# A hybrid diffusion backbone on eight cores: the projection's last unit, an exchange ring and a written order are changed

**Profile.** One profiled execution on the slowest core, in us unless ns is written; L12 is line 12 of the kernel. 1 busy time (PEld: TensorE's weight loads), 2 busy tenths in 40 slices (PEclk: granted clock), 3 DMA queues, 4 the chain that ended last, 5 costly groups with the idle time before them and its releaser, 6 DMA issues. The chain is left out here.

```text
span 1431.5 us, 20926 instructions; the slowest of 8 cores (1410.1 to 1431.5 us)
## 1 busy us (share of the span) xinstructions
PE 1257.0 (88%) x7908; PEld 1064.2 (74%) x7908; DVE 896.9 (63%) x1451; ACT 711.0 (50%) x1266; POOL 406.5 (28%) x376
## 2 busy tenths in 40 slices
PE   5498999999999956699999998997978957999996
PEld 1276777777778654487878887886858847999996
DVE  5678468578569481445555655554443866999853
ACT  4563551551451722365757675664655435544541
POOL 4254322322323310021303213130313466223201
PEclk9589999999999988799999999999987989999999
DMA  8540011121111079655676848566542422444560
GB/s 265 174 147 30 31 55 67 38 65 49 52 61 40 6 178 278 188 170 188 187 218 195 256 148 245 192 191 202 162 153 89 155 73 74 148 148 136 163 202 32
DMA packets 125460, 195.17 MB, mean 136 GB/s; under 512 B 16622, under 2 KB 87662, under 8 KB 121710
## 3 DMA queue, kind: packets, MB, share of 16 engines
q1 hardware_dynamic: 116720, 158.63, 36.6%
q10 hardware_dynamic: 8640, 35.20, 7.6%
HBM read 146.63 MB, written 46.96 MB: 135 GB/s over the span
## 5 line engine op out<-in xcount | busy, mean ns | idle before, releaser
L1539 POOL TENSOR_TENSOR early<-early,home 128x512 f32<-128x512 f32 x64 | 86.6, 1357 | 329.8 <-ACT early L1487 329.6
L1805 PE MATMUL tail_banks<-tail_in_hi,tail_w_split 128*128 128x272 f32 (+1 forms) x656 | 148.8, 317 | 0.8 <-POOL tail_w_split L1973 0.8
L987 PE MATMUL in_banks<-xh_rest,in_w_hi 128*128 128x512 f32 (+2 forms) x384 | 137.9, 359 | 0.0
L987 PE MATMUL in_banks<-xl_rest,in_w_hi 128*128 128x512 f32 (+2 forms) x384 | 135.2, 352 | 0.0
L987 PE MATMUL in_banks<-xh_rest,in_w_lo 128*128 128x512 f32 (+2 forms) x384 | 135.2, 352 | 0.0
L446 ACT ACTIVATE padded<-in_banks 128x384 f32<-128x384 f32 (+1 forms) x80 | 33.7, 466 | 173.2 <-PE in_banks L987 76.0
L1805 PEld LDWEIGHTS tail_banks<-tail_in_hi,tail_w_split 128*128 128x128 f32 x656 | 112.6, 189 | 1.1 <-issue 1.0
L1599 DVE TENSOR_TENSOR hy_by_channel<-filter_bank,early 128x512 f32<-128x512 f32 x64 | 44.2, 691 | 108.8 <-PE filter_bank L1380 56.2
L1805 PE MATMUL tail_banks<-tail_in_lo,tail_w_split 128*128 128x272 f32 (+1 forms) x328 | 103.9, 317 | 0.0
L1342 PEld LDWEIGHTS conv_bank<-hy_spectrum,early 128*128 128x128 f32 x512 | 67.3, 205 | 34.2 <-issue 27.9
L2070 DVE SCALAR_TENSOR_TENSOR ffn_hidden<-grid,tail_early,ffn_hidden 128x256 f32<-128x256 f32 x176 | 87.3, 496 | 7.7 <-ACT grid L1935 2.2
(11 more groups left out here) (251 smaller groups left out, 3245.2 us busy)
## 6 DMA issues: line engine op xcount, KB each, us to landing
swap_f_first_dram<-f_sent SPq DMA_DIRECT2D x64, 256.0 KB, 6.1
f_spectrum<-swap_f_first_dram SPq DMA_DIRECT2D x64, 256.0 KB, 6.0
swap_first_dram<-hy_sent SPq DMA_DIRECT2D x64, 256.0 KB, 3.9
hy_spectrum<-swap_first_dram SPq DMA_DIRECT2D x64, 256.0 KB, 4.7
tail_early<-w_up_in SPq DMA_DIRECT2D x29, 512.0 KB, 4.0
in_w_whole<-w_in_in SPq DMA_DIRECT2D x20, 512.0 KB, 4.1
home<-x_rows_in SPq DMA_DIRECT2D x17, 512.0 KB, 8.2
pre_dram<-in_result SPq DMA_DIRECT2D x8, 1088.0 KB, 5.5
```

The lines of the kernel that those rows point to most:

```text
L987: last = pe.matmul(by_tile(out, b), weight[:, u, k], in_block(first, rest, b, k), start=(k == 0 and j == 0), stop=(k == KM - 1 and j == 2))
L1539: nc.gpsimd.tensor_tensor(swapped[:, j % 2], swapped[:, j % 2], f_im[:, 4 * j:4 * j + 4], ALU.mult).then_inc(cross_ready, 1)
L1805: last = pe.matmul(out, weight[:, slot, i], value(k), start=(first and i == 0 and j == 0), stop=(final and i == tiles - 1 and j == 2))
```

**Timings so far.**

| | us |
|---|---|
| median of 3 runs | 1434.92 (1427.84 to 1435.70) |
| the profiled execution, its own time | 1433.35 |
| its span, slowest core (core 2) | 1431.5 |
| spans of the eight cores | 1410.1 to 1431.5 |
| PE busy | 1257.0 (88%) |
| DVE busy | 896.9 (63%) |
| ACT busy | 711.0 (50%) |
| POOL busy | 406.5 (28%) |

**Task.**

```
xn = rms_norm(x) * (1 + scale1) + shift1
proj = xn @ w_in                       # 1024 -> 2560 = 20 units of 128 channels
x_r, y_r, hy_in = split(proj)          # 512, 512, 3 * 512
xc = dwconv1d(x_r, rg_conv_w, rg_conv_b)            # 4 taps
h_f, h_b = rglru(xc, forward), rglru(xc, backward)  # gates, then a linear scan each way
o_r = (h_f + h_b) * gelu(y_r)
v, x1, x2 = split(dwconv1d(hy_in, hy_conv_w, hy_conv_b))   # 3 taps
z = x1 * fft_long_conv(v, filter(0), hy_bias[0])
z = x2 * fft_long_conv(z, filter(1), hy_bias[1])
x = x + gate1 * (concat(rms_norm(o_r), rms_norm(z)) @ w_out)
# then the modulated gated feed-forward with a depthwise convolution, and the last norm
```

**Change tried.** Four parts go together.

1. The last five units are `x y h h o`. The last `h` is computed with its blocks in the order 1, 2, 3, 4, 0. After its first two blocks stand the 24 two-column matmuls of the small unit, and after its last block the small unit's one block. The values that later blocks read lie elsewhere, so loads over the others may begin after two blocks and `beside_window`.
2. The small unit is no more convolved on VectorE. ScalarE copies it (six small copies), makes three scaled copies (514 columns each); GpSimd clears wrapped edges (four small products) and adds them (two adds); SyncE stores. Also the last sum of the two scans and its product with the gate move from VectorE to GpSimd.
3. `hy_sent` has eight slots and serves both exchanges; `f_sent` is gone. A slot is written again once the other exchange's store from it has landed.
4. `START`, `FIRST`, `BOTH`, `LAST` are written anew, and `L0` is cut into three: `L2` (two weights for the modulation), `L1` (gates), `L0` (the 2 MB back table).

```diff
-KINDS = ["xyhoh"] * (CT - 1) + ["xyohh"]
+KINDS = ["xyhoh"] * (CT - 1) + ["xyhho"]
...
-BLOCKS_FIRST = 3
+ROTATED = [1, 2, 3, 4, 0]
+def read_after(count):
+    return (sum(TILE_BLOCKS[ROTATED[count - 1]]) - DIRECT) * TILE_WORDS
...
+        def block_order(n):
+            return ROTATED if n == N_IN - 2 else range(blocks(n))
...
+                def store_last():
+                    sp.wait_ge(last_ready, 6)
+                    for (to, _), at in zip(WINDOW_PARTS, (0, LAST_CTX)):
+                        width = to.stop - to.start
+                        sp.dma_start(d["pre_own"][CT - 1][:, to], tap_parts[1][:, at:at + width]).then_inc(result_stored, 16)
...
-                sp.wait_ge(wb["block_done"], blocks_before(N_IN - 1) + BLOCKS_FIRST)
+                sp.wait_ge(wb["block_done"], blocks_before(N_IN - 2) + 2)
+                sp.wait_ge(beside_done, 1)
                 load_filter_inputs()
                 load_first_turn(["v", "first_table"])
+                sp.wait_ge(wb["block_done"], blocks_before(N_IN - 2) + 3)
+                load_first_turn(["second_table", "ctx_rolled_table", "ctx_back_table"])
                 store_mixed(CT - 1)
                 sp.wait_ge(state_done, 2 * CT)
                 sp.dma_start(d["states"], states[:]).then_inc(states_stored, 16)
-                store(N_IN - 1)
-                sp.wait_ge(wb["block_done"], blocks_before(N_IN))
-                load_first_turn(["second_table", "ctx_rolled_table", "ctx_back_table"])
+                store(N_IN - 2)
+                store_last()
...
+                def last_unit():
+                    channel = 3 * CT + UNITS[N_IN - 1][1]
+                    act.wait_ge(x_gated, NB * CT)
+                    act.wait_ge(beside_done, 1)
+                    for column, to in enumerate((1 + WINDOW_LAT, 0)):
+                        nc.scalar.activation(last_padded[:, to:to + 1], last_beside[:, column:column + 1],
+                                             ACT.Copy).then_inc(last_prepared, 1)
+                    act.wait_ge(wb["block_done"], blocks_before(N_IN))
...
+                    for tap in (0, 2, 1):
+                        at = cw0 + channel * 4 + tap + 1
+                        bias = params[:, cb0 + channel:cb0 + channel + 1] if tap == 1 else 0.0
+                        nc.scalar.activation(tap_parts[tap], last_padded[:, tap:tap + LAST_WIDTH], ACT.Identity,
+                                             bias=bias, scale=params[:, at:at + 1]).then_inc(last_prepared, 1)
...
-                    if direction:
+                    if direction and ct < CT - 1:
...
-                    if UNITS[n][0] != "y":
+                    if UNITS[n][0] != "y" and n < N_IN - 1:
                         convolve(n)
...
+                pool.wait_ge(scanned, 12 * CT)
+                for _, at in WINDOW_PARTS:
+                    last = nc.gpsimd.tensor_tensor(forward_h[:, at], forward_h[:, at], backward_h[:, at], ALU.add)
+                last.then_inc(summed, 1)
...
+                for n, tap in enumerate((0, 2)):
+                    nc.gpsimd.tensor_tensor(tap_parts[1], tap_parts[1], tap_parts[tap], ALU.add).then_inc(last_ready, 1)
...
+                        if n == N_IN - 2 and done == 2:
+                            pe.wait_ge(wb["ready"], N_IN)
+                            pe.wait_ge(gate_done, gate_number(CT, 0, 0, 0) - 2)
+                            beside_window(last_beside, (N_IN - 1) % 2, True)
...
-START = in_order("t0 t1 g0 C1 t2 r0 t3 g1 g2 g3 t4 g4 t5 g5 t6 g6 r1 t7 g7 L0 f0 C4 f1 f2 f3 r2 h0 f4 f5 h1 r3 f6 h2 "
-                 "h3 f7 h4 h5 h6 h7")
+START = in_order("t0 t1 t2 g0 r0 t3 g1 g2 t4 g3 g4 t5 t6 g5 C1 t7 g6 r1 L2 g7 f0 L1 f1 f2 C4 f3 r2 h0 L0 f4 f5 h1 r3 "
+                 "f6 h2 h3 f7 h4 h5 h6 h7")
...
-        sent = sb("hy_sent", [P, 4, 4, P])
+        sent = sb("hy_sent", [P, 8, 4, P])
...
-        f_sent = sb("f_sent", [P, 4, 4, P])
...
+                elif stage == "load_first_gates":
                     load_gates(engine, 0, 0)
+                elif stage == "load_first_late":
                     for c in range(2):
...
-                        sp.wait_ge(sent_done[j % 4], sends_before("first", j, turn, f_turn) * 16 + 16)
+                        sp.wait_ge(sent_done[j], turn * 16 + 16)
...
-                        if sends_before(stage, j, turn, f_turn):
-
-                            act.wait_ge(sent_done[j % 4], sends_before(stage, j, turn, f_turn) * 16)
-                        nc.scalar.activation(sent[:, j % 4].rearrange("p q c -> p (q c)"), bank,
+                        act.wait_ge(f_sent_done[j], turn * 16 + 16)
+                        nc.scalar.activation(sent[:, j].rearrange("p q c -> p (q c)"), bank,
                                              ACT.Copy).then_inc(out[stage], 1)
...
-                        if sends_before(stage, j, turn, f_turn):
-                            act.wait_ge(f_sent_done[j % 4], sends_before(stage, j, turn, f_turn) * 16)
-                        nc.scalar.activation(f_sent[:, j % 4].rearrange("p q c -> p (q c)"), filtered,
+                        if f_turn:
+                            act.wait_ge(sent_done[j], f_turn * 16)
+                        nc.scalar.activation(sent[:, j].rearrange("p q c -> p (q c)"), filtered,
                                              ACT.Copy).then_inc(out[stage], 1)
```

More of the change, by code:

```diff
@@ L319, in first_bank @@
         def first_bank(n):
-            return NB - blocks(n) if UNITS[n][0] == "o" else 0
+            return NB - 2 if UNITS[n][0] == "o" else 0
         def bank_user(n, bank):
@@ L466, in evict @@
                         act.wait_ge(x_ready, x_before(n))
-                    for b in range(blocks(n)):
-                        if n in GATES_IN and b == GATES_IN[n][2] and not ahead:
+                    for done, b in enumerate(block_order(n)):
+                        if n in GATES_IN and done == GATES_IN[n][2] and not ahead:
                             gates(*GATES_IN[n][:2])
@@ L609, in _ @@
                 nc.scalar.activation(y_own[:], y_own[:], ACT.Gelu_apprx_tanh).then_inc(y_ready, 1)
-                for n in range(2, N_IN):
+                for n in range(2, N_IN - 1):
                     evict(n)
@@ L613, in _ @@
                         decays(*GATES_IN[n][:2])
+                last_unit()
             @block.vector
@@ L1193, in hyena @@
                   filter_order.append((stage, j, f_turn)) if stage in ("taps", "f_first", "f_second") else None)
-        def sends_before(stage, j, turn, f_turn):
-            return (f_turn if stage == "f_first" else turn) * 2 + j // 4
         with nc.Block() as block:
```

99 lines of the change are left out of this document (64 added, 35 removed).

**Estimate beforehand.** The prediction took TensorE to bound the turns and DMA transfers the stretch before `h0`; from the profiled 1433.35 us it subtracted 13.6 (`h0`) and 4 (turns), giving 1415.8, predicted as 1416, range 1402 to 1430.

**After the run.** Faster: a run takes 0.9% less time than it did.

The changed kernel takes 1420.39 us (median of 16 executions) where the kernel before takes 1434.36 (median of 16): the ratio of the executions compared is 0.991, 95% interval 0.989 to 0.993. That is 13 us faster; 1416 was predicted, with a range of 1402 to 1430. The comparison leaves disturbed executions out. The profiled execution took 1431.97 us and is the slowest of those compared, so it shows the losses of this change better than its usual time.

The account below looks back on a forecast made before the run.

Parts of the forecast that it names:

- TensorE has two blocks done at 442.9 + 11.4 = 454.3: End of projection: TensorE finishes the last `h`'s first two blocks at 454.3, then idles 7.7 us until 462.0.
- ready at 458.58 + 3.46 = 462.0: End of projection: the convolved `x` that the gates need is ready at 462.0, using 3.46 us from the trace before.
- cover of 3.5 us: Before the barrier: VectorE ends at 528.5, leaving 3.5 us in which GpSimd's new work costs nothing on VectorE.
- The 504.7 of the loads: End of projection: loads begin at about 504.7, 7.7 us earlier, worked back from TensorE's end at 524.9.
- The count of steps up to `g7`: `START`: 19 steps up to `g7` take 19.0 us from the barrier, putting the filter's last copy at 551.0.
- The round trip of 17.6: `START`, filter's last copy to `h0`: 17.6 us, the middle between 12.7 and 22.5, putting `h0` at 568.6.
- 16.0 at 255, 62.7 us: Transfers up to `h0`, limit by bytes: 16.0 MB at 255 GB/s take 62.7 us, from 504.7 to 567.4.
- I take a gain of 4, near to the low end, since the order of the DMAs does not change: The turns: a gain of 4 us, between a gain of 21 and a loss from pairing `s` steps.
- little of 34.2 reaches TensorE: The turns: eight slots remove ScalarE's 34.2 us of ring waits, but little reaches TensorE, whose second step needs the eighth fetch.
- The rival that the paired `s` lose time: The turns: paired `s` steps in `BOTH` make TensorE wait for VectorE, 23.8 us over seven turns; 1444, chance 0.08.
- The rival that only the barrier moves: `START` keeps its 48.3 us from barrier to `h0`; gains only 1.9 us and 2 from the turns; 1429.5, chance 0.14.
- the free exchange: `START`: transfers are no limit, round trips are 12.7 us, `h0` at 563.7, turns gain 10 us; 1405, chance 0.18.

Follow-up runs that it names:

- start late: The changed kernel with the gates' load L1 and modulation weights' load L2 issued behind `h0` in `START`, not ahead of it; 1413.58 us, ratio 0.983 to before.
- ring only: The kernel before with one ring of eight slots for both exchanges, its own projection and orders kept; 1425.64 us, ratio 0.996 to before.
- long convolutions only: The kernel before, its projection kept, with the changed long convolutions (ring of eight, new orders, L0 cut in three); 1411.67 us, ratio 0.989 to before.

**Why the prediction came out as it did, step by step.**

*The end of the projection.* The loads begin at 504.87 (504.7 forecast), the first sigmoid starts at 461.17 (464.6) and the barrier opens at 530.2 (532.0). The times are near, but the way to them was another. TensorE's idle time of 7.7 us did not occur: it is the 0.39 at 458.67. Two steps failed. "TensorE has two blocks done at 442.9 + 11.4 = 454.3": it waited 1.85 us for ScalarE's copy at 445.28, and the two blocks behind it, at a clock of 0.66 from 445 to 450, were done near 458.3. And "ready at 458.58 + 3.46 = 462.0": the convolution of `x` was done at 458.6, 3.4 us earlier. VectorE in the changed kernel, and on core 6 of the kernel before:

```profile
445.58 11.63 DVE L717 SCALAR_TENSOR_TENSOR home<-padded,params,home 128x2048 f32<-128x2048 f32 x6
457.25 1.36 DVE L730 SCALAR_TENSOR_TENSOR home<-wrapped,params,home 128x8 f32<-128x8 f32 x8
```

```profile
446.52 11.51 DVE L672 SCALAR_TENSOR_TENSOR home<-padded,params,home 128x2048 f32<-128x2048 f32 x6
458.06 1.36 DVE L685 SCALAR_TENSOR_TENSOR home<-wrapped,params,home 128x8 f32<-128x8 f32 x8
...
459.26 1.92 POOL L138 TENSOR_TENSOR in_w_hi<-in_w_whole,zero 128x1024 fp32r<-128x1024 f32 x1 [4.03 <-DMA in_w_whole<-w_in_in]
```

On core 2 before, the two groups took 13.23 and 3.46 us, and there a weight split of GpSimd began at 456.13, inside them:

```profile
445.31 13.23 DVE L672 SCALAR_TENSOR_TENSOR home<-padded,params,home 128x2048 f32<-128x2048 f32 x6
...
456.13 2.26 POOL L138 TENSOR_TENSOR in_w_hi<-in_w_whole,zero 128x1024 fp32r<-128x1024 f32 x1 [4.29 <-DMA in_w_whole<-w_in_in]
```

On core 6 before it began at 459.26, behind them, and the same instructions on the same kernel took 11.51 and 1.36. On core 0 it began at 456.08, behind the first group and inside the second: 11.51 and 3.06. In the changed kernel this split isn't there at that time. So the duration I had copied contained a collision that the new order removes.

The Trainium skill (SBUF — State Buffer, "SBUF: two separate sides") says that the two engines' shared ports are held for a whole instruction by whichever starts first. By that rule the trace agrees: cores 0 and 6 are controls for it inside one kernel. The same rule bore on the new last unit, where two more steps failed. Core 2 of the changed kernel, VectorE, GpSimd and SyncE's queue:

```profile
503.75 0.66 DVE L730 SCALAR_TENSOR_TENSOR in_result<-wrapped,params,in_result 128x8 f32<-128x8 f32 x4
...
520.20 6.36 DVE L717 SCALAR_TENSOR_TENSOR in_result<-padded,params,in_result 128x1024 f32<-128x1024 f32 x6
526.60 1.45 DVE L730 SCALAR_TENSOR_TENSOR in_result<-wrapped,params,in_result 128x8 f32<-128x8 f32 x4
...
524.48 3.11 POOL L1001 TENSOR_TENSOR home<-home 128x514 f32<-128x514 f32 x2
...
504.44 0.32 SPq L378 DMA_DIRECT2D pre_dram<-in_result  x1
...
528.07 0.32 SPq L378 DMA_DIRECT2D pre_dram<-in_result  x1
528.44 1.33 SPq L388 DMA_DIRECT2D pre_own_dram<-home  x2
```

The "cover of 3.5 us" wasn't there. TensorE ended at 519.7 and not at 524.9, GpSimd's adds at 527.6 and not at 530.4, and VectorE, at 528.05 (528.5), was the last after all: the store that waits for it goes out at 528.07, the small unit's two behind it. VectorE's last two groups took 6.36 and 1.45 us beside GpSimd's products and adds, where the kernel before took 5.52 and 0.66, so 1.6 us (up to 2.7 was allowed for) that the prediction held to be free stood in front of the barrier.

The 504.7 of the loads was luck. It was worked out back from the end of TensorE that didn't come about; the last two-column matmul was done at 501.4, and the loads then stood in SyncE's queue behind the store of the first `h`, which waited for VectorE until 504.4 (the first of the lines above) and went out at 504.44.

*From the barrier to `h0`.* 36.6 us were forecast, 43.0 came on core 2 and 39.4 on the mean core. The count of steps up to `g7` held: its copy came 18.5 us behind T0 (19.0). The round trip of 17.6 was the miss, 24.5 on this core, still above the upper bound of 22.5. The list of DMAs from 504 to 573.2 says why:

```profile
DMA packets 12808, 16.90 MB, mean 244 GB/s; under 512 B 5269, under 2 KB 10389, under 8 KB 12037
...
swap_f_first_dram<-hy_sent SPq DMA_DIRECT2D x8, 256.0 KB, 9.1
```

16.9 MB at 244 GB/s are 69.3 us, where 16.0 at 255, 62.7 us, were worked out: the 1088 KB store issued at 504.44 falls into the stretch now, and the sum had no term for it. A store took 9.1 us there, not 6.1, and SyncE stood on it. Gain of `h0`: 8.9 us on core 2 and 11.7 on the mean core (580.4 to 568.7), for 13.6. That moving 2.1 MB behind `h0` brings it 8 us forward was shown on *start late*. The Trainium skill (DMA: Bandwidth & Descriptors, "Queues, rings and completion order") has the queues take turns on the engines; that the bulk on ScalarE's queue delays SyncE's fetches agrees with it (11 us for 4.8, above).

*The turns.* "I take a gain of 4, near to the low end, since the order of the DMAs does not change" failed in both halves. The order did change for the bulk: M0 moved ahead by two steps, and met the last fetches of the values. Core 2 of the profile lost 7.6 us of its gain behind `h0`, with 23.0 us of waits for those fetches in the turns (15.3 before). And the ring was worth more than its waits let see: "little of 34.2 reaches TensorE" was 10 to 13 us on the mean core. They reached TensorE as waits for VectorE (5.6 us of the mean core's) and for the exchange (1.8), and as a lower clock behind them. The rival that the paired `s` lose time is refuted: TensorE's wait for VectorE at L1410 is 2.5 us in the profile after (5.7 before), and *ring only* against *long convolutions only* gives 432.2 and 433.9, no more apart than two executions of one kernel. The rival that only the barrier moves is refuted by `h0`, the free exchange by its 24.5 us.

*The sum.* It was made on one core, at one point. The mean core's gain was about 19 us in one comparison (1400.9 against the 1419.5 of before's profile) and 22 in the other, more than the 17.6 forecast; the slowest core's was 13 in one comparison and 18 in the other. The forecast lay between the two because an overestimate in START met an underestimate in the turns, and because nothing in it priced the spread of the cores. That the total came near is therefore in part luck.

**What to carry to other kernels.**

With eight cores and one time, look first at the distance between the slowest and the mean core: the mean core's gain is what a change offers, and it is kept only as far as no core falls out of step. A bulk load issued beside the last fetch of an exchange costs little on most cores and 8 us on one; moved behind the fetch it takes those waits away. Whether that shortens the time depends on what sets the slowest core then, so look at each core's granted clock before a difference of under 1% is put down to an order. A ring of buffers that seems too short may be one whose stores are held up: look at what else moves then. Before copying a duration from a trace, see whether the instruction ran beside the engine that the change moves: another core of the same kernel may hold the undisturbed value.

**What the runs showed of the hardware that I had not expected.**

- A stalled TensorE pays again: over 20 us that hold waits of 1.85 and 2.98 us the granted clock was 0.66 on the mean, and a turn that took 62.5 us on another core took 71.6.
- Two neighbouring cores can run a whole turn at a granted clock of 0.81 while TensorE is busy 59.1 of 60 us; that costs 8 us. It was seen on each of the four pairs of neighbours, in five profiles, with the other pair of a die at 1.00. The cause stays open.
- Beside a weight split of GpSimd (1024 columns) eight 8-column operations of VectorE took 3.46 us (3.06 on another core), without one 1.36.
